# Softmax sums of four heads in one PSUM bank, with narrower columns of ones

## The diff under test

From pass 2 on (the third), the sums of all four heads go to one bank: each head fills 32 partitions of it, with 32 columns of ones, in eight matmuls after the second pair's `o`. The plan of banks has one bank less per pass. ScalarE takes one Ln of that bank into `ln_d`, which uses the pooling's scratch `sA`, and four Exps, each from a head's 32 partitions of `ln_d` to 32 partitions of `R[p]`, so that a head's reciprocals stand twice, over its 64 partitions. VectorE waits for four counts of `s_rec` per pair.

```diff
@@ psum_plan
             take(("o", s[1], s[2]))
-            take(("d", s[1], s[2]))
+            if s[1] < 2 or s[2] == 1:
+                take(("d", s[1], s[2]))
@@ build_nc
+        ln_d = sA[:, 0:T]
@@ tensor, attn_out
-                bd = take(("d", c, p))
-                for i in range(2):
-                    for mb in range(2):
-                        ins = e.matmul(ps[i * 64:(i + 1) * 64, bd, :], lhsT=ones_b[:, 0:64],
-                                       rhs=E[:, (p * 2 + i) * 2 + mb, :], start=(mb == 0), stop=(mb == 1))
-                ins.then_inc(s_fill[bd])
+                if c < 2:
...
+                elif p == 1:
+                    bd = take(("d", c, 1))
+                    for h in range(4):
+                        for mb in range(2):
+                            ins = e.matmul(ps[h * 32:(h + 1) * 32, bd, :], lhsT=ones_b[:, 0:32], rhs=E[:, h * 2 + mb, :],
+                                           start=(mb == 0), stop=(mb == 1))
+                    ins.then_inc(s_fill[bd])
@@ scalar
+            def recip_ln(c):
+
+                e.wait_ge(s_ytp, 3 * c + 3)
+                evacuate(("d", c, 1), ln_d, AF.Ln)
+
+            def recip_spread(c, p):
+
+                e.wait_ge(s_yta, 2 * (c - 1) + p + 1)
+                read_out(("d", c, 1))
+                for i in range(2):
+                    for k in range(2):
+                        h = 2 * p + i
+                        r = 64 * i + 32 * k
+                        e.activation(out=R[p][r:r + 32, :], in_=ln_d[32 * h:32 * h + 32, :], func=AF.Exp,
+                                     scale=-1.0).then_inc(s_rec)
@@ scalar, passes 2 to 7
                 post_norm(c - 1, 1)
-                recip(c, 0)
-                recip(c, 1)
+                recip_ln(c)
+                recip_spread(c, 0)
+                recip_spread(c, 1)
@@ vector, attn_out
-                e.wait_ge(s_rec, 2 * c + p + 1)
+                e.wait_ge(s_rec, 2 * c + p + 1 if c < 2 else 4 + 8 * (c - 2) + 4 * (p + 1))
```

More of the change, by code:

```diff
@@ L432, in attn_out @@
                 ins.then_inc(s_fill[bo])
-                bd = take(("d", c, p))
-                for i in range(2):
-                    for mb in range(2):
-                        ins = e.matmul(ps[i * 64:(i + 1) * 64, bd, :], lhsT=ones_b[:, 0:64],
-                                       rhs=E[:, (p * 2 + i) * 2 + mb, :], start=(mb == 0), stop=(mb == 1))
-                ins.then_inc(s_fill[bd])
+                if c < 2:
+                    bd = take(("d", c, p))
+                    for i in range(2):
+                        for mb in range(2):
+                            ins = e.matmul(ps[i * 64:(i + 1) * 64, bd, :], lhsT=ones_b[:, 0:64],
+                                           rhs=E[:, (p * 2 + i) * 2 + mb, :], start=(mb == 0), stop=(mb == 1))
+                    ins.then_inc(s_fill[bd])
+                elif p == 1:
+                    bd = take(("d", c, 1))
+                    for h in range(4):
+                        for mb in range(2):
+                            ins = e.matmul(ps[h * 32:(h + 1) * 32, bd, :], lhsT=ones_b[:, 0:32], rhs=E[:, h * 2 + mb, :],
+                                           start=(mb == 0), stop=(mb == 1))
+                    ins.then_inc(s_fill[bd])
             def out_proj(c, i):
```

## The program it belongs to

```python
def hybrid_layer(x, mem, pre_w, mem_norm_w, w_in, conv_w, pool_w, pool_scale, w_kv, w_out, post_w):
    h = rmsnorm(x, pre_w)                       # x: (8, 4096, 1024)
    proj = h @ w_in                             # 1024 -> 2816
    xc, bg, cg, gc, xp, gp, q, ga = jnp.split(proj, splits, axis=-1)
    y_conv = bg * short_conv_causal(cg * xc, conv_w)
    y_pool = multiscale_pool(xp, pool_w, pool_scale)
    y_att = memory_attention(q, rmsnorm(mem, mem_norm_w), w_kv)
    y = jnp.concatenate([y_conv * jax.nn.silu(gc),
                         y_pool * jax.nn.silu(gp),
                         y_att * jax.nn.silu(ga)], axis=-1) @ w_out
    return x + rmsnorm(y, post_w)

def memory_attention(q, mem_n, w_kv):           # 4 heads of 64, 256 memory tokens
    ...
    scores = jnp.einsum('bshd,bmhd->bhsm', qh, kh).astype(jnp.float32) * (HEAD_DIM ** -0.5)
    probs = jax.nn.softmax(scores, axis=-1).astype(q.dtype)
    out = jnp.einsum('bhsm,bmhd->bshd', probs, vh)
    return out.reshape(b, s, D_ATT)
```

## The kernel as it stood

| what | value |
|---|---|
| median of 3 runs | 492.9 us |
| profiled execution, its time | 490.34 us |
| its span, slowest core (all: 486.3 to 488.8) | 488.8 us |
| PE busy | 466.9 us (96%) |
| DVE busy | 333.8 us (68%) |
| ACT busy | 271.0 us (55%) |
| POOL busy | 35.0 us (7%) |
| chain that ended last | PE 84%, DMA 5%, DVE 4%, issue 3%, ACT 2% |
| of the chain: L352 (`in`), L453 (`y`), L430 (`o`), L436 (`d`) | 55%, 21%, 2%, 1% |
| mean granted TensorE clock of the cores | 0.993 to 0.999 |

### One profiled run, no edit

The page is one execution under the profiler, slowest core; times in us unless marked ns, Lnnn a source line. Parts: engine busy times, 40 slices in busy tenths (PEclk is TensorE's granted clock), DMA queues, the critical chain, the costliest instruction groups (busy, mean ns, idle before and its releaser), DMA issues.

```text
span 488.8 us, 8160 instructions; the slowest of 8 cores (486.3 to 488.8 us)
## 1 busy us (share of the span) xinstructions
PE 466.9 (96%) x2319; PEld 210.1 (43%) x2319; DVE 333.8 (68%) x501; ACT 271.0 (55%) x529; POOL 35.0 (7%) x85
## 2 busy tenths in 40 slices
PE   2979989999999999999999999999999999999995
PEld 2534644434444344443444344443444344443442
DVE  3431488698878478973898467873898558752986
ACT  5273686685644665456643756446734743447344
POOL 3290010010001000000001000000001000000000
PEclk9989999999999999999999999999999999999998
DMA  7999999528128811891238511691139211511124
GB/s 194 222 183 192 165 186 253 183 37 249 61 79 201 280 46 43 193 281 45 84 88 227 206 43 44 151 310 57 44 101 192 97 44 45 165 51 43 44 86 172
DMA packets 45133, 65.85 MB, mean 135 GB/s; under 512 B 27817, under 2 KB 31010, under 8 KB 45090
## 3 DMA queue, kind: packets, MB, share of 16 engines
q1 hardware_dynamic: 39680, 56.40, 38.2%
q0 software_dynamic: 5360, 8.91, 12.4%
q10 hardware_dynamic: 50, 0.01, 0.0%
HBM read 51.16 MB, written 16.78 MB: 139 GB/s over the span
## 4 chain that ended last, share of the span: by engine, by line
PE 84%; DMA 5%; DVE 4%; issue 3%; ACT 2%; DVEq 0%; SPq 0%; ACTq 0%; POOLq 0%
PE ps_all L352 55%; PE ps_all L453 21%; DMA xin<-x 4%; PE ps_all L418 2%; PE ps_all L430 2%; DMA w_in_sb<-w_in 2%; PE ps_all L436 1%; PE ps_all L336 1%; DVE ta L890 1%; DVE ta L884 1%; PE ps_all L462 1%; DVE ta L878 1%; DVE tpost L913 1%; ACT xr L664 0%; DVE xT L807 0%
## 5 line engine op out<-in xcount | busy, mean ns | idle before, releaser
L352 PE MATMUL ps_all<-xT,w_in_sb 128*128 128x512 bf16 x1352 | 302.9, 379 | 0.4 <-DVE xT L807 0.4
L352 PEld LDWEIGHTS ps_all<-xT,w_in_sb 128*128 128x128 bf16 x1352 | 129.1, 98 | 161.4 <-issue 15.8
L453 PE MATMUL ps_all<-w_out_sb,YT 128*128 128x512 bf16 x496 | 111.5, 379 | 0.7 <-DVE tpost L913 0.7
L913 DVE SCALAR_TENSOR_TENSOR tpost<-ps_all,rstd_y,postw_bc 128x1024 f32<-128x1024 f32 x28 | 35.9, 1282 | 69.2 <-ACT rstd_y L527 69.0
L453 PEld LDWEIGHTS ps_all<-w_out_sb,YT 128*128 128x128 bf16 x496 | 47.9, 98 | 59.6 <-issue 3.0
L519 ACT ACTIVATE junk<-ps_all 128x1024 bf16<-128x1024 f32 (+1 forms) x33 | 32.9, 998 | 68.8 <-PE ps_all L453 68.3
L519 ACT ACTIVATE junk<-xin 128x1024 bf16<-128x1024 f32 x32 | 33.7, 1054 | 12.8 <-DMA xin<-x 11.6
L854 DVE SCALAR_TENSOR_TENSOR sB<-sA,wcol 128x525 f32<-128x525 f32 (+1 forms) x48 | 36.5, 760 | 5.4 <-DVE sA L850 0.5
L918 DVE TENSOR_TENSOR xr<-tpost,xr 128x1024 f32<-128x1024 f32 x28 | 34.3, 1225 | 5.6 <-DVE tpost L913 4.7
L514 ACT ACTIVATE E<-ps_all 128x512 bf16<-128x512 f32 x64 | 35.0, 608 | 0.0
L800 DVE TENSOR_SCALAR hb<-xin,rstd_in 128x1024 bf16<-128x1024 f32 x32 | 22.5, 750 | 16.6 <-ACT rstd_in L527 16.6
(11 more groups left out here) (96 smaller groups left out, 375.9 us busy)
## 6 DMA issues: line engine op xcount, KB each, us to landing
xin<-x SPq DMA_DIRECT2D x32, 512.0 KB, 8.8
xr<-x SPq DMA_DIRECT2D x28, 512.0 KB, 11.3
out<-xr SPq DMA_DIRECT2D x28, 512.0 KB, 2.7
w_in_sb<-w_in POOLq DMA_DIRECT2D x8, 288.0 KB, 32.9
w_in_sb<-w_in POOLq DMA_DIRECT2D x8, 224.0 KB, 8.8
w_in_sb<-w_in POOLq DMA_DIRECT2D x8, 192.0 KB, 14.6
out<-xin SPq DMA_DIRECT2D x3, 512.0 KB, 2.6
w_out_sb<-w_out POOLq DMA_DIRECT2D x5, 256.0 KB, 50.4
```

The source lines that it names most:

```text
L352: ins = e.matmul(ps[:, b, :], lhsT=weights(name, kb), rhs=xT[c % 2][:, kb, :], start=(kb == 0), stop=(kb == KB - 1))
L453: ins = e.matmul(ps[:, b + half, :], lhsT=YT[c % 2][:, kb, i * 128:(i + 1) * 128], rhs=w_out_sb[:, kb, half * 512:(half + 1) * 512], start ...
L913: e.scalar_tensor_tensor(out=tpost[:].rearrange("p (a f) -> p a f", a=2), in0=ps[:, b:b + 2, :], scalar=rstd_y[:, i:i + 1], in1=postw_bc[: ...
```

## On the chip

New time over old: 1.0114, so slower.

The changed kernel takes 498.01 us (median of 4 runs, 495.51 to 498.21) against 492.66 us (median of 4) before: ratio 1.0114, 95% interval 1.0086 to 1.0142. It is slower by 5.35 us, on the other side of the forecast, and near the 498 us named there for another reason than the one that held. In some executions of any of the kernels the cores of one die ran at a lower granted clock and took longer; the medians and ratios here leave those out.

A forecast was written before the change was run, and what follows sets the result against it. TensorE was taken to bound the kernel from the third pass on; six passes of 0.43 + 0.07 gave 3.0 us at best, likeliest 2.7, so 490.2 us was predicted, range 489.0 to 492.9.

The forecast's parts named there:

- bound by TensorE: From the third pass on, the chain of waits is one unbroken run of TensorE's matmuls from 136 us to the end, softmax sums included.
- stream side by side: Sum matmuls: four column groups run side by side as two do, so eight take two steps, 0.43 us, not twice 0.43.
- The forecast's way to slower: Narrow sum matmuls that don't overlap need eight steps, 0.87 us more per pass, 5.2 in all: 498 us; slower had chance 0.06.
- The saving: TensorE, six passes of 0.43 + 0.07: 3.0 us at best, likeliest 2.7, 0.4 if four groups run no better than two.
- The cg2 term: Block cg2 no longer waits for the bank the first attention product must leave: some 0.07 us per pass.
- The sums: Softmax sums on TensorE: eight matmuls over four column groups take 0.43 us per pass in place of twice 0.43.
- The step that failed: ScalarE: one Ln and four Exps of about 0.63 us replace two and two; first reciprocal ends near 288.2, not 285.6.
- The reasoning on slack: First product moves about 1.2 us, taps some 1.5; both have slack before the next post-norm, so no stall at the output block.

## Review

### Why the prediction was wrong

The main cause of the measured outcome: the reciprocals became eight Exps of 32 partitions per pass, 5.19 us of ScalarE in a row behind the sums of all heads, where there were two Exps of 0.63, and the work queued behind them freed the banks of an output block too late. TensorE then started that block about 1.06 us late (0.9 us of it shown as idle) in each pass from the fourth to the seventh, and 1.3 us late in the third. With two Exps of 128 partitions in place of the eight, which leaves out the copying of each head's reciprocals and keeps the rest of the change, the kernel ran at 0.9961 of the old time (0.9939 to 0.9983); with six (the copying left out for the first pair) at 0.9964; with eight, the change itself, at 1.0114; with ten at 1.032.

- The kernel was said to be bound by TensorE from the third pass on. Right: the old chain is unbroken there, and what the kernel with two Exps saved on TensorE came out as time, 55.39 us per pass for 55.77.
- Four narrow matmuls were said to stream side by side. Right: eight of them last 0.62 us in the timeline, as four of double width lasted 0.60. The forecast's way to slower, narrow matmuls that don't overlap, named a time, 498 us, that the kernel happened to take, but it isn't what happened: TensorE was faster.
- The saving was put at up to 0.50 us per pass, 0.43 for the sums and 0.07 for a wait of the block cg2, an input block, for the bank of the first attention product. Measured: 0.38. The cg2 term held (the sixteen matmuls of the blocks cg1 and cg2 took 3.53 us from their start to the next block's, and take 3.46). The sums gave 0.30: the two attention stages took 2 x 0.99 us and take 0.56 + 1.12. The four streams overlap as hoped; what the forecast hadn't priced is a change of tile width, 0.10 of the missing 0.13 us: from the first matmul of the values to the first of the sums it was 0.46 us with both 64 wide, and is 0.56 with 64 and then 32. The Trainium skill says of this in "TensorEngine Tiling (Array Packing)", Key Properties, that a change of tiling mode drains TensorE; the 0.10 us here fits that.
- **The step that failed** is the count of ScalarE's work: "one Ln and four Exps replace two and two". The loop over heads and copies makes four Exps per pair, and it is called for both pairs: one Ln and eight. (The description of the change names the same four.) ScalarE's addition was thus taken for about 0.6 us a pass (5 instructions for 4) and is over 3: 0.60 + 8 x 0.65 = 5.8 us for 2.46. The second pair's reciprocal ended 1.4 us after the sums before, and ends 6.0 us after them now.
- From that count followed that ScalarE's taps of the convolution, behind the Exps, would move by some 1.5 us and the slack ahead of the next output block would take it. Three lines of the timeline before, the block that holds the banks, ScalarE's sum of squares of it and the next block:

```profile
289.63 3.62 PE L453 MATMUL ps_all<-w_out_sb,YT 128*128 128x512 bf16 x16
293.40 1.02 ACT L519 ACTIVATE junk<-ps_all 128x1024 bf16<-128x1024 f32 x1 [0.68 <-PE ps_all L453]
298.26 3.62 PE L453 MATMUL ps_all<-w_out_sb,YT 128*128 128x512 bf16 x16
```

Before, VectorE had scaled that block by 296.64 us, 1.6 us ahead of TensorE's next start at 298.26, of which 0.26 us pass from such an end to a start that waits for it: 1.36 us of slack. The sum of squares that leads to the scaling began 3.77 us after TensorE started the block and now begins 6.20 after, 2.43 later (the first tap moved by 4.0). That is 1.07 more than the slack, and the next block does start 1.06 us later. The reasoning on slack was right in kind: with four of the six extra Exps the kernel ran as fast as with none of them.
- The narrower partition range saves nothing on ScalarE: an Exp of 128 partitions took 0.631 us before and one of 32 takes 0.627. The forecast had used that. The Trainium skill, "ScalarE: Activation LUTs", What ACT_TABLE_LOAD costs, gives 186 ns + 0.833 ns per element of the free axis for an activation with immediate scale and bias on a tile of 128 partitions: 613 ns for 512, an estimate from that page, near the measured 631.
- In the last pass there is a further loss: TensorE waits 0.8 us for the first product's bank, and VectorE, now behind, is the chain from 465.6 us almost to the end. That pass and the tail lost 1.49 us.

What stays open: how much of the 1.1 us per pass between eight Exps and two (56.47 against 55.39) would be left if the first pair's reciprocal didn't wait for the second pair's sums. Cutting the old kernel's Exps into eight without that wait cost 0.57 us per pass (56.34 against 55.77), but through the first product's bank and not an output block's (which had 1.16 us to spare there), so the two don't subtract.

### What to carry to other kernels

Count the instructions that a loop in the diff really issues, per pass and per call, before pricing them: on ScalarE an Exp over a quarter of the partitions took as long as a full one (0.627 and 0.631 us), so the same work cut into four costs at least four times as much. An engine off the chain has slack that can be read from the trace (when the buffer was released, and when the bottleneck took it); compare the whole shift with it, since below the threshold an addition is free and above it each further instruction cost its full length here. A saving on the bottleneck engine that is paid for on another should be tried with the payment left out: that run shows what the saving is worth.

### What the runs showed of the hardware

- Exps over fewer than 128 partitions didn't overlap each other, two full ones did. Two of 128 partitions lasted 1.15 us together, so the second began 0.52 us after the first; two of 64 lasted 1.28 and eight of 32 lasted 5.19, one every 0.65 us, though nothing between them waits. That is 0.13 us for each, about 1 us of the pass. Why wasn't tried.

Timeline of ScalarE in the kernel with six Exps:

```profile
288.58 1.28 ACT L638 ACTIVATE R<-sA 64x512 f32<-64x512 f32 x2
289.89 2.58 ACT L645 ACTIVATE R<-sA 32x512 f32<-32x512 f32 x4
```

- TensorE's matmuls on separate column groups overlapped although the program lists both of a group before the next group's: eight matmuls of 32 columns, in four such couples, were over in two steps (0.56 us to the start of the next block, where a strict order with couples would need five steps of about 0.22).
- TensorE's clock fell behind some of its waits. In the kernel with ten Exps it stood idle for 2.2 to 2.5 us before an output block in five passes; after six of these forty waits on the eight cores the granted clock was 0.50 (1.2 GHz) and the pass some 1.7 us longer. Behind the waits of 0.9 to 1.2 us in the kernel with eight it fell on no core. Why it fell after some and not after others wasn't tried.
